# Spatial products between two projection tiles, and the second gathered row added through TensorE

## The diff under test

There are two parts. In the projection of both layers the 32 spatial products stand between the second and the third tile of the second half of the third piece, and no longer ahead of the first tile; ScalarE's square of the gated result moves likewise among its four copies. In the last layer alone, VectorE makes four diagonal matrices with the second gate of each token; TensorE multiplies the second gathered row of each tile by them and sums that into the PSUM banks that already hold the late rows; VectorE adds only the first gathered row by itself, and adds the late rows of a tile later in its order.

```diff
@@ ScalarE, projection
-                act.wait_ge(*c_out(l, 2))
-                done(act, nc.scalar.activation(squares, cuv[:, :, 0:256], ACT.Square), g_sq)
                 for t in range(T):
+                    if t == 2:
+                        act.wait_ge(*c_out(l, 2))
+                        done(act, nc.scalar.activation(squares, cuv[:, :, 0:256], ACT.Square), g_sq)
                     act.wait_ge(*proj(l, 8 + t + 1))
...
@@ ScalarE, final norm (X_DONE = (4, 7, 10, 12))
-                act.wait_ge(*x_moe(DEPTH - 1, 4 * t + 4))
+                act.wait_ge(*x_moe(DEPTH - 1, X_DONE[t]))
                 norm_tile("mix", t)
@@ VectorE, end of the layer
+                last = l + 1 == DEPTH
+                if last:
+                    dve.wait_ge(*xg_tp(l, 2 * E))
+                    for t in range(T):
+                        done(dve, scale_(gate_diag[:, t, :], ident[:, :], gate[:, 1, t:t + 1]), late_made if t == T - 1 else dve_step)
...
                 def add_gathered(t):
                     dve.wait_ge(*pair_loaded[t](l, 2))
-                    for c in range(2):
+                    for c in range(1 if last else 2):
                         done(dve, nc.vector.scalar_tensor_tensor(X[:, t, :], yg[2 * t + c], gate[:, c, t:t + 1],
                                                                  X[:, t, :], ALU.mult, ALU.add), x_moe)
...
-                    for t in range(1, T):
-                        add_late(t)
-                        if t + 1 < T:
-                            add_gathered(t + 1)
-                            final_tile(t - 1)
-                    final_tile(T - 2)
-                    final_tile(T - 1)
+                    add_gathered(0)
+                    add_gathered(1)
+                    add_late(0)
+                    add_gathered(2)
+                    add_late(1)
+                    final_tile(0)
+                    add_gathered(3)
+                    add_late(2)
+                    final_tile(1)
+                    add_late(3)
+                    final_tile(2)
+                    final_tile(3)
@@ TensorE, projection
-                        if half and s == 2:
-                            pe.wait_ge(*ws_ready(l, 1))
-                            pe.wait_ge(*g_out(l, 1))
-                            for t in range(T):
...
                         for t in range(T):
+                            if half and s == 2 and t == 2:
+                                pe.wait_ge(*ws_ready(l, 1))
+                                pe.wait_ge(*g_out(l, 1))
+                                for q in range(T):
+                                    for k in range(G):
+                                        o = (q % 2) * 256 + k * 64
+                                        ins = mm(bank[6 + q // 2][:, o:o + 64], wsT[:, k, :], cuv[:, q, 256 + k * 64:320 + k * 64])
+                                    if q % 2:
+                                        ins.then_inc(c_mm.sem, 1)
@@ TensorE, end of the last layer
-                        mm(bank[2 * t + n][:, :], late_cols[:, t, :], yo[:, 1, 512 * n:512 * n + 512]).then_inc(late_mm.sem, 1)
+                        ins = mm(bank[2 * t + n][:, :], late_cols[:, t, :], yo[:, 1, 512 * n:512 * n + 512], True, l + 1 < DEPTH)
+                        if l + 1 < DEPTH:
+                            ins.then_inc(late_mm.sem, 1)
+                if l + 1 == DEPTH:
+                    pe.wait_ge(*late_made(l, 2))
+                    for t in range(T):
+                        pe.wait_ge(*pair_loaded[t](l, 2))
+                        for n in range(2):
+                            mm(bank[2 * t + n][:, :], gate_diag[:, t, :], yg[2 * t + 1][:, 512 * n:512 * n + 512], False, True).then_inc(late_mm.sem, 1)
```

More of the change, by code:

```diff
@@ L91 @@
 OVER = 3 * E
+X_DONE = (4, 7, 10, 12)
 B_AT = [0, 512, 1024, 896]
@@ L239, in trunk @@
         late_cols = cut(work, 1024, T, P)
+        gate_diag = cut(work, 1536, T, P)
         x_over, h_over, a_over, t_over = cut(work, 3072, D), cut(work, 2048, D), cut(work, 9728, F), cut(work, 9216, F)
@@ L1578, in final_tile @@
                          out_ready)
[L1580 to L1583, removed]
+                if not last:
+                    add_gathered(0)
+                    add_late(0)
+                    add_gathered(1)
                     for t in range(T):
```

## The computation

```python
for l in range(2):
    h = rmsnorm(x, norm_mix[l])
    aq, ak, av, bq, bk, bv, cu, cv = split(h @ w_in[l])        # 1024 -> 2816 columns
    ya = diff_attention(...); yb = stick_breaking(...)
    # chunk_spatial_gating, for each chunk of 128 tokens and each of 4 groups of 64 channels:
    #   s = tril(w_spatial) @ rmsnorm(gelu(cv)) + b_spatial ;  yc = gelu(cu) * s
    x = x + concat(ya, yb, yc) @ w_out[l]
    x = x + memory_cross_attention(...)
    # hierarchical MoE: two experts for each token, out of 16
    x = x + gate_0 * y[expert_0] + gate_1 * y[expert_1]
out = rmsnorm(x, norm_final)
```

## The kernel as it stood

| | |
|---|---|
| time, median of 3 | 1446.25 us (1445.48 to 1448.56) |
| profiled execution: time / span | 1446.1 us / 1444.1 us |
| TensorE (PE) busy | 1313.8 us, 91% |
| VectorE (DVE) busy | 982.8 us, 68% |
| ScalarE (ACT) busy | 802.6 us, 56% |
| chain that ended last | PE 78%, DVE 11%, issue 5%, ACT 4%, DMA 1% |
| mean granted clock of TensorE | 0.951 of full speed |

### Its profile

One profiled execution on the slowest core, in us unless ns is written; L12 is line 12 of the kernel. 1 busy time (PEld: TensorE's weight loads), 2 busy tenths in 40 slices (PEclk: granted clock), 3 DMA queues, 4 the chain that ended last, 5 costly groups with the idle time before them and its releaser, 6 DMA issues.

```text
span 1444.1 us, 17698 instructions
## 1 busy us (share of the span) xinstructions
PE 1313.8 (91%) x6300; PEld 1048.5 (73%) x6300; DVE 982.8 (68%) x1396; ACT 802.6 (56%) x1147; POOL 93.0 (6%) x97
## 2 busy tenths in 40 slices
PE   3999999989889999999959999989993999999992
PEld 3787775668677888888748777657763788888871
DVE  3643347664578888888874434676455888888886
ACT  3343334443437888888753434445443688888862
POOL 1000000000011011000140000000001001111002
PEclk9999999899979999999989999999995999999997
DMA  8131013016049999999473101110423699999934
GB/s 289 61 115 59 1 59 117 1 59 259 18 173 352 398 413 416 411 413 402 167 211 111 65 0 59 63 55 1 194 120 141 253 409 410 413 412 413 418 148 175
DMA packets 52849, 297.96 MB, mean 206 GB/s; under 512 B 8848, under 2 KB 11952, under 8 KB 39216
## 3 DMA queue, kind: packets, MB, share of 16 engines
q1 hardware_dynamic: 32192, 243.28, 42.6%
q0 software_dynamic: 9232, 33.98, 6.5%
q10 hardware_dynamic: 11360, 19.86, 3.6%
HBM read 274.03 MB, written 23.07 MB: 206 GB/s over the span
## 4 chain that ended last, share of the span: by engine, by line
PE 78%; DVE 11%; issue 5%; ACT 4%; DMA 1%; ACTq 0%; POOL 0%; POOLq 0%; DVEq 0%
PE bank L1604 67%; PE bank L1700 2%; PE bank L1998 2%; PE bank L1687 2%; DVE ring_r L1030 2%; PE bank L1618 1%; DVE X L1030 1%; DVE X L1560 1%; PE bank L2051 1%; DVE st L1277 1%; DVE split_r L1030 1%; DVE st L1030 1%; DMA ring<-y_dram,pos_y 1%; DVE hT L1027 1%; ACT xn L643 1%
## 5 line engine op out<-in xcount | busy, mean ns | idle before, releaser
L1604 PE MATMUL bank<-ring_r,split_r 128*128 128x512 f32 (+1 forms) x1984 | 589.7, 387 | 12.5 <-DVE split_r L1030 12.5
L1604 PE MATMUL bank<-split_r 128*128 128x512 f32 x1664 | 539.9, 399 | 13.4 <-DVE split_r L1030 11.0
L1030 DVE TENSOR_TENSOR ring_r<-ring,split_r 128x2048 fp32r<-128x2048 f32 x196 | 443.1, 2288 | 60.3 <-ACT split_r L927 55.3
L927 ACT ACTIVATE split_r<-ring 128x2048 fp32r<-128x2048 f32 x192 | 366.3, 1917 | 108.5 <-PE bank L1604 86.0
L1604 PEld LDWEIGHTS bank<-ring_r,split_r 128*128 128x128 f32 x1984 | 362.0, 192 | 82.0 <-DVE split_r L1030 14.4
L1604 PEld LDWEIGHTS bank<-split_r 128*128 128x128 f32 x1664 | 317.1, 191 | 80.1 <-DVE split_r L1030 12.5
L1030 DVE TENSOR_TENSOR ring_r<-ring,ring_r 128x2048 fp32r<-128x2048 f32 (+1 forms) x28 | 59.9, 2140 | 118.3 <-ACT ring_r L717 116.1
L1030 DVE TENSOR_TENSOR split_r<-bank,split_r 128x512 fp32r<-128x512 f32 x112 | 74.5, 687 | 36.4 <-ACT split_r L853 26.5
L591 POOL DMA_INDIRECT work<-xn_dram,lists x32 | 54.3, 1698 | 462.3 <-PE bank L1998 417.0
L815 ACT ACTIVATE hT<-bank,st 128x512 f32<-128x512 f32 (+3 forms) x64 | 33.7, 527 | 60.3 <-DVE st L1277 59.3
L1604 PE MATMUL bank<-ring 64*128 64x512 f32 (+3 forms) x128 | 53.8, 502 | 5.9 <-ACT hT L815 5.9
(11 more groups left out here) (231 smaller groups left out, 1379.8 us busy)
## 6 DMA issues: line engine op xcount, KB each, us to landing
ring<-in_w_gate SPq DMA_DIRECT2D x32, 2048.0 KB, 10.4
ring<-in_w_up SPq DMA_DIRECT2D x32, 2048.0 KB, 10.1
ring<-in_w_down SPq DMA_DIRECT2D x32, 2048.0 KB, 10.7
ring<-in_w_in SPq DMA_DIRECT2D x10, 2048.0 KB, 8.2
y_dram<-work ACTq DMA_DIRECT2D x30, 512.0 KB, 10.5
ring<-in_w_out SPq DMA_DIRECT2D x4, 2048.0 KB, 7.8
xn_dram<-xn POOLq DMA_DIRECT2D x2, 2048.0 KB, 8.9
X<-in_x SPq DMA_DIRECT2D x4, 512.0 KB, 7.6
```

The lines of the kernel that those rows point to most:

```text
L927: nc.scalar.activation(hi, w, ACT.Copy).then_inc(e_hi.sem, 1)
L1030: return nc.vector.tensor_tensor(o, a, b, op)
L1604: return nc.tensor.matmul(o, w, v, start=first, stop=last)
```

## Forecast, written ahead of the run

TensorE was taken to bound the projection and VectorE the last 25 us. Savings of 4.55 us in the first layer and 2.7 at the end, 7.25 off 1446.25, gave 1439.0, put at 1439.4 for small waits; range 1437.2 to 1442.8.

## Measured

Run time went down by 0.5%.

The changed kernel takes 1438.71 us, the median of 18 executions (1436.13 to 1446.09); the kernel before, on the same chips, 1446.1 us (1435.16 to 1451.45). The ratio is 0.995, with a 95% interval of 0.9934 to 0.9966: between 4.9 and 9.5 us less (0.0034 and 0.0066 of 1446.1). The profiled execution took 1439.04 us, with a span of 1437.1 us and a mean granted clock of 0.958 (0.951 before).

A forecast was written before the change was run, and what follows sets the result against it.

The forecast's parts named there:

- TensorE's wait in the first layer: First layer, ahead of the spatial products: wait and slower products go, 1.22 + 1.41 + 1.92 = 4.55 us; nothing in the second.
- That the fall goes when the wait goes: First layer's spatial and projection products: without the wait the clock stays up, saving 1.41 and 1.92 us.
- At the end, the sum: End of the last layer: four adds of 1.30 us leave VectorE, 5.2 us, less some 2.5 us of waits, net 2.7.
- new waits: VectorE at the end waits some 2.5 us in all, for the second tile's row and the first tile's sums.
- The step that missed: Behind the first layer's stage: what follows waits for TensorE and shifts with it, as no transfer runs there.
- The strongest way to the other side: Both layers: 64-column products lower the clock without a wait, diagonal products run at half clock; about 1449.5 us; slower 0.03.

## Review

### Why the prediction came out right, and where a step of it missed

The forecast was 1439.4 us, 7.25 us less by the sum and a little less for small waits; 1438.71 was measured, a ratio of 0.995 (0.9934 to 0.9966).

**The main cause is TensorE's wait in the first layer and the half clock that mostly follows it.** The kernel before lets TensorE stand still for 1.22 us until VectorE has normalised the rows for the 32 spatial products; the granted clock was 0.50 of full speed soon after, and the spatial products took 5.09 us and the 48 projection products behind them 13.09. With the spatial products between two projection tiles they took 3.68 us, the clock stayed at 1.00, and the stage around them (from ScalarE's table load ahead of the spatial normalisation to the first stick-breaking score) went from 28.70 to 24.03 us: 4.67 us, where the forecast had 4.55. With this move alone the stage took 24.04 us, and the kernel 0.9957 of its time before (0.9942 to 0.9972). The Trainium skill, on the page "TensorE: Matmul & The Clock Gate" (Part 1), describes TensorE's clock as gated between 1.2 and 2.4 GHz by how busy the engine has lately been; the traces agree on the two levels, with 0.50 and 1.00 granted.

**That the fall goes when the wait goes was an inference. It held, but the fall is a matter of chance, and a wait of this length does not bring it by itself.** Six extra products that filled the wait, with the order left as it was, kept the clock at 1.00 in the traced execution and made the kernel faster, 0.9974 (0.9958 to 0.999). A wait of 1.24 us made in the second layer, which had none, was followed by a clock of 0.50 there, and its stage went from 25.61 to 30.26 us. So neither the narrow products (the spatial ones, 64 columns each) by themselves nor the first layer is the cause. But the clock did not fall every time: over the eight traced executions it fell behind four of five waits of 1.2 us ahead of the spatial products, behind both of two waits of 2.5 and 2.9 us, and in none of nine passes of the same products without a wait. Where the wait stood and the clock stayed up, the stage took 25.50 us, so the wait alone is worth 1.47 us and the fall another 3.2; the forecast counted the fall as if it came every time.

Nor is the wait by itself the cause. The same eight traces hold 80 other waits of 1.26 to 1.54 us ahead of products of 512 columns, with the clock at 1.00 in the 5 us before them, and in the 8 us behind them it fell at none. One of them in the kernel before, with the clock behind it:

```profile
331.95 3.02 PE L1604 MATMUL bank<-ring_r,split_r 128*128 128x512 f32 x12 [1.54 <-DVE split_r L1030]
```

```profile
331.95:340.00 8.05, 8.05 (x44) 6.98 (x45) 2.07 (x3) 1.63 (x5) 0.28 (x1) 1.00 0.12 24
```

It did fall at eight of eight waits of 1.57 to 1.70 us, each of which stood 1.1 us behind another wait of 1.2 to 1.4 us. So what stands around a short wait counts as well. That the narrow products behind the wait make the difference in the spatial stage would fit, but is not shown: no run put products of 512 columns behind the same wait.

**At the end, the sum was right and its terms lay a little differently.** Four adds of about 1.3 us, 5.2 us, went from VectorE to TensorE as eight products with diagonal matrices, and 2.5 us of new waits were forecast. VectorE's waits came to 2.9 us: 2.42 for the second tile's gathered row and only 0.48 for the diagonal products, whose cost was 0.88 us each (0.89 forecast). The two waits overlap: the first tile's sums were ready at 1415.21 us, so without the wait for the row VectorE would have stood still until then for the products. From the first gather to the end of the span it took 34.54 us for 37.12: 2.58 us, with 2.7 forecast. With the end changed alone it took 34.5 us too. With the new order of adds alone, and no row moved to TensorE, the stretch up to the last tile's scaling took 32.4 us, against 31.6 before and 29.0 in the changed kernel: the gain is the four adds, not the order.

**The step that missed is that everything behind the first layer's stage would simply shift with it.** Between the first layer's stage and the second's, the profiled execution gave back 1.96 us. Most of it lies at the layers' border: there the first add came 8.88 us after the first gather began (711.34 to 720.22) where it had been 7.11 (716.77 to 723.88), as GpSimd's first gather instruction took 3.02 us and not 0.94. In the kernel before that gather began just ahead of VectorE's subtraction for the next layer's weights, in the changed kernel just behind its start:

```profile
716.77 0.94 POOL L559 DMA_INDIRECT ring<-y_dram,pos_y  x1 [61.36 <-DMA y_dram<-work]
717.23 4.67 DVE L1030 TENSOR_TENSOR ring_r<-ring,split_r 128x2048 fp32r<-128x2048 f32 x2 [1.19 <-ACT split_r L715]
```

```profile
711.25 4.68 DVE L1033 TENSOR_TENSOR ring_r<-ring,split_r 128x2048 fp32r<-128x2048 f32 x2 [0.54 <-ACT split_r L717]
711.34 3.02 POOL L561 DMA_INDIRECT ring<-y_dram,pos_y  x1 [61.24 <-DMA y_dram<-work]
```

In all eight traces every one of the 24 gathers that began while such a subtraction of 128x2048 ran took 1.9 to 3.0 us, the other 104 took 0.9 to 1.9, and the first gather at the border took 0.94 where it began ahead of it. The change need not bring this about: with a wait added only in the second layer, later on, that stretch from gather to add took 8.68 us, and with the move alone 7.01. Another 1.08 and 0.62 us in other stretches went the other way, so that 4.67 + 2.58 = 7.25 us were left almost whole as 7.0 us between the two spans. That closeness is in part luck: single executions of one kernel lay as far apart as 1435.16 and 1451.45 us.

**The strongest way to the other side did not come about.** It was that the narrow products lower the clock even without a wait, in both layers, and that the diagonal products run at half clock. In the second layer the stage kept its 25.60 us, and the diagonal products took 0.88 us each, no more than the products with the last expert's rows before them (0.89).

What stays open: just after the first stick-breaking scores, right behind the stage, the granted clock was 0.57, as the mean of 4 us, in the changed kernel's second layer and, with the move alone, in the first. The 36 projection products there took 9.96 and 10.01 us and not 8.43, so that some 1.5 us were given back. It happened in two of the four traced passes with the spatial products between the tiles, and in none of the twelve with them ahead of the tiles. Whether the new order makes it likelier was not tried.

### What to carry to other kernels

A short wait of TensorE in the middle of a dense stretch can cost several times its own length, when what follows runs at half the clock: here 1.22 us cost 4.67. Most waits of that length in these traces did not, so look at the granted clock behind each one, and where it falls put independent products in front of the one that waits. Where VectorE alone sets the end and TensorE has just gone idle, a multiply and add by a value for each row can go to TensorE as a diagonal matrix summed into a bank that is read anyway; what it gains is the adds taken away less the new waits, here 5.2 - 2.9 us and a little of timing. With a spread of 16 us between executions, gains of 2.6 us are read from marks within a trace, and the total only from many executions.

### What the runs showed of the hardware that I had not expected

- The same wait of 1.22 us ahead of the 32 spatial products, behind the same instructions, was followed by a granted clock of 0.50 in three traced executions and of 1.00 in another: the stage took 28.70 us three times, and 25.50 once. Behind 80 waits of 1.26 to 1.54 us ahead of products of 512 columns the clock stayed at 1.00.
- Behind a wait twice as long the fall was dearer: the spatial products took 6.80 us behind 2.48 us of standing still, 4.79 to 5.42 where the clock fell behind 1.22, and 3.68 without a wait.
- Six products that nobody uses, put where TensorE stood still ahead of the spatial products, made the kernel faster, 0.9974 of its time (0.9958 to 0.999).
- GpSimd's first gather at the layers' border took 0.94 us in five of the profiled executions and 2.3 to 3.0 in three; the first add followed its start by 6.9 to 7.2 us in the five and by 8.2 to 8.9 in the three. In the three, and in none of the five, VectorE's subtraction of 128x2048 was running when it began.
